# Delta rule of a two-layer trunk: the diagonal blocks leave packed in one transfer, and their inverses come back compact

## The chip, the core and the metric

The kernel runs on one core of a Trainium2 chip. The metric is the device time of one execution in microseconds (us). All arithmetic is 32-bit. Engines are named as in the profile: PE is TensorE, DVE is VectorE, ACT is ScalarE, POOL is GpSimd, SP is SyncE.

## What is computed

A trunk of two layers works on 512 tokens of width 2048. The part that matters is the gated delta rule of the first layer: eight heads, 512 tokens in chunks of 64. Each chunk needs the solution of a unit lower triangular system.

```python
n_mat = jnp.where(strict, jnp.einsum('bhnid,bhnjd->bhnij', k_beta, k) * gamma, 0.0)
rhs = jnp.concatenate([v * beta[..., None], k_beta * jnp.exp(decay)[..., None]], axis=-1)
sol = lax.linalg.triangular_solve(eye + n_mat, rhs, left_side=True, lower=True, unit_diagonal=True)
...
v_new = u_i - jnp.einsum('bhcd,bhde->bhce', w_i, state)
o = jnp.einsum('bhcd,bhde->bhce', qd_i, state) + jnp.einsum('bhij,bhje->bhie', qk_i, v_new)
```

## The kernel before

**The stream of chunks.** The whole program is one stream of weight chunks (1024 rows of output by input, 512 KB each). SP loads a chunk into one of four raw slots when the slot's last chunk has been split (`load`, L314: it waits on `lo_ready`). ACT copies it to a rounded high half (`split`, L420), DVE subtracts that to get the low half (`split`, L1222), and PE multiplies (`chunk`, L819): four groups of six matmuls of 128x512, in which high and low halves of weights and input are paired (L837 to L839). PE waits for the chunk's low half before the first group.

**Rounds and places.** The first projection takes eight rounds of 16 chunks (`ab_round`). Round 0 projects heads 0 and 1. Rounds 1 to 4 project the next ones and at the same time run the delta rule of the two heads that the round before projected; rounds 1 to 3 are one loop, round 4 is written out. A round has 64 places, one behind each group of six matmuls: place 4c+k stands in chunk c behind group k. The steps of the delta rule (`D_HOPS`, called `tr`, `dk`, `qb`, `e0` and so on) are dealt to the places by `weighted`, in proportion to a table of replies (`D_REPLY`, L123) between a first and a last place (L126). At its place PE runs the step's matmuls, and ACT and DVE run their part of the same step in their own order of instructions, where the splits, the convolutions of the projected values and the gates stand too. So an engine that waits in a step holds up everything behind it, splits included.

**The steps.** `begin` squares q (ACT). `tr` transposes k; ACT squares and scales it (L474, L480), DVE scales it (L1339). `dk` makes decays and k times k; DVE turns them into the triangular matrix `n_t` (L1345 to L1351, counter `nt`). `qb` makes q times k and transposes v: PE waits for `nt` and for the gated v (`s21`, L899 and L900). The values v of a round are convolved and gated in chunks 0 to 2 of the next round (`evacuate`); the last gate of v stands in chunk 2, group 3.

**The blocks.** The matrix of each 128 tokens and head holds eight diagonal blocks of 16 by 16, 64 blocks in all. In `qb` ACT issues eight transfers that write them to DRAM (L485: 16 partitions, 8 pieces of 64 bytes in each), `e0` reads them back with one block to a partition (L499), `e1` and `e2` invert them on DVE, `e3` writes the inverses to DRAM (L502), and `e4` issues 16 transfers that lay them, and their transposes, on the diagonals of `inv` and `inv_t` (L507, L508), which POOL has cleared. PE has nothing to do in `e0` to `e4`. `p4` (L907 to L915) is the first PE step that needs the inverses; `y4`, `p5` and `y5` double the block size twice, `uw` applies the result, and `r0` to `s7` run the recurrence over the eight chunks of 64.

**Places of before**: tr 12, dk 16, qb 21, e0 23, e1 24, e2 27, e3 29, e4 31, p4 33, y4 34, p5 36, y5 37, uw 39, r0 41, then one step to a place up to s7 56, and ft 60.

## Time and profile before

| | |
|---|---|
| median of 3 runs | 2554.77 us (2553.47 to 2555.37) |
| profiled execution | 2554.72 us, its span 2552.9 us |
| PE busy | 2414.9 us, 95% of the span |
| DVE busy | 1295.5 us, 51% |
| ACT busy | 800.9 us, 31% |
| share of the last chain: PE, DVE, issue, DMA | 81%, 8%, 6%, 2% |
| mean granted clock of PE | 0.977 of full speed |

Busy shares are means over stages with different limits. Matmuls overlap in the records (one lasts 0.39 us, and the next starts 0.23 us behind it), so 95% busy still leaves room for waits. A stretch is read by what PE waits for in it. Four stretches of about 136 us, from 124.7 us on, are rounds 1 to 4.

### The profile page before, as it was taken

The numbers are of one execution on the slowest core, as the hardware profiler recorded it, in microseconds if no ns is written. First come the engines' busy times: TensorE is split into PE (matmuls) and PEld (weight loads), VectorE is DVE, ScalarE is ACT, GpSimd is POOL, SyncE is SP. The second block draws the span as 40 slices with busy tenths as digits, with TensorE's granted clock in tenths as the row PEclk, the third lists the DMA queues.
The fourth block names the chain that finished last, engine by engine and source line by source line (L and its number), as shares of the span: only waits on it lengthen the run. The fifth ranks groups of instructions, "written<-read, shape, count | busy, mean of one in ns | idle before, by whom it ended". The sixth has DMA issues, their size and how long they took to land.

```text
span 2552.9 us, 29609 instructions
## 1 busy us (share of the span) xinstructions
PE 2414.9 (95%) x11620; PEld 1999.6 (78%) x11620; DVE 1295.5 (51%) x1713; ACT 800.9 (31%) x1344; POOL 264.9 (10%) x190
## 2 busy tenths in 40 slices
PE   7989989898999999999999899999999999999986
PEld 6768778787877778888877778888888888887765
DVE  5555545563555647553364684433433344433746
ACT  4223323232434436442243342212212222322341
POOL 3010101010101101001130230000000000011304
PEclk9999999998999999999999999999999999999997
DMA  6522323243343433453312223233333332332212
GB/s 171 92 64 56 72 59 68 61 68 61 86 107 91 83 74 109 139 190 92 98 58 66 91 62 111 83 99 99 99 99 99 99 99 83 109 97 83 75 55 77
DMA packets 237421, 228.75 MB, mean 90 GB/s; under 512 B 23313, under 2 KB 230673, under 8 KB 237329
## 3 DMA queue, kind: packets, MB, share of 16 engines
q1 hardware_dynamic: 222720, 225.38, 32.2%
q10 hardware_dynamic: 14608, 2.10, 0.5%
q8 instruction: 63, 1.03, 0.2%
q14 instruction: 30, 0.24, 0.0%
HBM read 222.46 MB, written 4.98 MB: 89 GB/s over the span
## 4 chain that ended last, share of the span: by engine, by line
PE 81%; DVE 8%; issue 6%; DMA 2%; ACT 2%; ACTq 2%; POOL 0%; SPq 0%; DVEq 0%; POOLq 0%
PE acc L837 22%; PE acc L839 21%; PE acc L838 21%; PE acc L1132 2%; PE acc L1133 2%; PE acc L1137 2%; DVE weights_lo L1222 1%; DVE work L1701 1%; PE m L915 1%; DMA diagonal_blocks<-work 1%; PE m L983 1%; PE m L1163 1%; PE m L949 1%; PE m L921 1%; PE m L936 1%
## 5 line engine op out<-in xcount | busy, mean ns | idle before, releaser
L837 PE MATMUL acc<-input_hi,weights_hi 128*128 128x512 f32 (+1 forms) x2848 | 1129.4, 397 | 50.4 <-DVE weights_lo L1222 40.4
L839 PE MATMUL acc<-input_hi,weights_lo 128*128 128x512 f32 (+1 forms) x2848 | 1104.4, 388 | 0.0
L838 PE MATMUL acc<-input_lo,weights_hi 128*128 128x512 f32 (+1 forms) x2848 | 1103.5, 387 | 0.0
L1222 DVE TENSOR_TENSOR weights_lo<-weights_raw,weights_hi 128x1024 fp32r<-128x1024 f32 x400 | 537.9, 1359 | 394.0 <-ACT weights_hi L420 392.5
L837 PEld LDWEIGHTS acc<-input_hi,weights_hi 128*128 128x128 f32 x2848 | 541.0, 190 | 173.6 <-DVE weights_lo L1222 39.8
L420 ACT ACTIVATE weights_hi<-weights_raw 128x1024 fp32r<-128x1024 f32 x400 | 417.3, 1056 | 677.9 <-PE acc L839 540.9
L839 PEld LDWEIGHTS acc<-input_hi,weights_lo 128*128 128x128 f32 x2848 | 540.0, 190 | 109.8
L838 PEld LDWEIGHTS acc<-input_lo,weights_hi 128*128 128x128 f32 x2848 | 541.4, 190 | 102.5 <-issue 1.9
L1934 POOL TENSOR_TENSOR work<-work 128x512 f32<-128x512 f32 x56 | 72.5, 1294 | 428.2 <-ACT work L711 424.2
L1870 POOL TENSOR_TENSOR small<-small 128x4 f32<-128x4 f32 (+1 forms) x20 | 25.5, 1274 | 842.6 <-DVE small L1443 388.5
L1638 DVE COPY work<-acc 128x512 f32<-128x512 f32 x64 | 41.6, 687 | 134.0 <-PE acc L839 120.8
L711 ACT ACTIVATE work<-work 128x512 f32<-128x512 f32 x60 | 37.0, 633 | 196.0 <-DVE work L1638 196.0
L1942 POOL TENSOR_TENSOR residual<-residual,work 128x512 f32<-128x512 f32 x52 | 83.2, 1618 | 59.4 <-DVE work L1659 59.4
L1132 PE MATMUL acc<-input_hi,weights_hi 128*128 128x512 f32 x192 | 78.3, 408 | 6.5 <-DVE input_hi L1666 6.5
L1797 DVE TENSOR_TENSOR work<-acc,rstd_rows 128x512 f32<-128x512 f32 x32 | 20.6, 686 | 122.9 <-PE acc L839 122.9
L1133 PE MATMUL acc<-input_hi,weights_lo 128*128 128x512 f32 x192 | 77.7, 405 | 0.0
L1930 POOL MEMSET work<- 128x512 f32 x4 | 2.1, 524 | 666.7 <-DVE work L1824 647.8
L1466 DVE SCALAR_TENSOR_TENSOR work<-work,parameters 128x511 f32<-128x511 f32 (+2 forms) x72 | 53.5, 743 | 4.9 <-DVE work L1463 1.0
L1137 PE MATMUL acc<-input_lo,weights_hi 128*128 128x512 f32 x192 | 53.5, 402 | 0.0
L1659 DVE SCALAR_TENSOR_TENSOR work<-work,parameters,m 128x512 f32<-128x512 f32 x64 | 45.9, 737 | 11.2 <-PE m L816 11.2
L559 ACT ACTIVATE work<-m,small 128x128 f32<-128x128 f32 (+3 forms) x64 | 33.2, 523 | 55.2 <-DVE small L1433 55.2
L1132 PEld LDWEIGHTS acc<-input_hi,weights_hi 128*128 128x128 f32 x192 | 37.9, 198 | 15.2 <-issue 7.1
(257 smaller groups left out, 2042.9 us busy)
## 6 DMA issues: line engine op xcount, KB each, us to landing
weights_raw<-in_ab_w_in SPq DMA_DIRECT2D x128, 512.0 KB, 5.2
weights_raw<-in_c_w_in SPq DMA_DIRECT2D x128, 512.0 KB, 3.9
weights_raw<-in_m_w_kv SPq DMA_DIRECT2D x32, 512.0 KB, 3.4
weights_raw<-in_ab_w_out SPq DMA_DIRECT2D x32, 512.0 KB, 4.7
weights_raw<-in_m_w_q SPq DMA_DIRECT2D x32, 512.0 KB, 3.4
weights_raw<-in_c_w_out SPq DMA_DIRECT2D x32, 512.0 KB, 4.1
residual<-in_x SPq DMA_DIRECT2D x32, 256.0 KB, 5.2
weights_raw<-in_m_w_o SPq DMA_DIRECT2D x16, 512.0 KB, 3.4
```

The source lines that it names most:

```text
L420: act.activation(w_hi[:, s * CW:(s + 1) * CW], raw[:, c * CW:(c + 1) * CW], ACT.Copy)\
L837: pe.matmul(out, w_hi[:, o:o + P], hi(kt), start=kt == 0, stop=False)
L838: pe.matmul(out, w_hi[:, o:o + P], lo(kt), start=False, stop=False)
L839: last = pe.matmul(out, w_lo[:, o:o + P], hi(kt), start=False, stop=kt == last_kt)
L1132: pe.matmul(bank(p0 + n, j), w_hi[:, o:o + P], H_hi[:, x], start=kt == 0, stop=False)
L1133: pe.matmul(bank(p0 + n, j), w_lo[:, o:o + P], H_hi[:, x], start=False, stop=False)
L1137: last = pe.matmul(bank(p0 + n, j), w_hi[:, o:o + P], H_lo[:, x], start=False, stop=kt == KT - 1)
L1222: TTO(w_lo[:, s * CW:(s + 1) * CW], raw[:, c * CW:(c + 1) * CW], w_hi[:, s * CW:(s + 1) * CW].bitcast(F32), ALU.subtract).then_inc(lo_read ...
L1466: STT(out=dst[:, k:T], in0=conv_in[:, 0:T - k], scalar=tap(3 - k), in1=dst[:, k:T], op0=ALU.mult, op1=ALU.add).then_inc(*EV.did(f"c{sec}{n ...
L1659: STT(out=yt(k), in0=yt(k), scalar=pcol(post, layer * KT + k), in1=M[1], op0=ALU.mult, op1=ALU.mult)\
L1934: pool.tensor_tensor(acc_sq, acc_sq, sqt[:, (k % 2) * T:(k % 2 + 1) * T], ALU.add)\
L1942: pool.tensor_tensor(xt(k), xt(k), yt(k), ALU.add).then_inc(*(NG if r < 3 else FG).did(f"x{k}"))
```

## The change

- **Packing.** Behind `n_t` in step `dk`, DVE masks the diagonal blocks into the tile `diagonal` (it is `inv`) and sums over the eight block columns, so that 128 partitions of 128 numbers (`blk_out`) hold all blocks. A new constant `blocks` is the mask.
- **The way out** is one transfer on SP's queue ahead of the load of chunk 8 (it waits for counter `blk`), with pieces of 512 bytes. ACT's eight transfers of `qb` are gone.
- **The DRAM layout changes sides**: `e0` now reads 64 by 16 pieces of 64 bytes, and `e3` writes 64 by 32 pieces of 64 bytes; `e4` is two transfers of 128 by 512 bytes into `blk_back`.
- **Spreading.** A new step `e5` lets DVE multiply the compact inverses with the mask into `inv` (`t16`) and `inv_t` (`tt16`). PE's `p4` waits for `t16` in place of the transfers, `y4` for `tt16`. POOL's two clears are gone.
- **Places.** The steps are dealt from 4 to 61, with a few other weights; `begin` moves from chunk 2 to chunk 0. Places now: tr 4, dk 9, qb 14, e0 17, e1 19, e2 22, e3 24, e4 26, e5 28, p4 29, y4 31, p5 33, y5 34, uw 36, r0 38, s0 39, and on with gaps of one or two to s7 57 and ft 61.

```diff
-D_REPLY = {"tr": 7.0, "dk": 8.0, "qb": 3.0, "e0": 3.0, "e1": 3.5, "e2": 4.0, "e3": 3.0, "e4": 3.5, "p": 1.7, "y": 3.0, "uw": 3.0,
+D_REPLY = {"tr": 7.0, "dk": 8.0, "qb": 4.5, "e0": 2.5, "e1": 3.3, "e2": 3.5, "e3": 2.7, "e4": 3.2, "e5": 1.5, "p": 1.7, "y": 3.0, "uw": 3.0,
...
-D_SLOTS, B_SLOTS = weighted(D_HOPS, 12, 60, D_REPLY), weighted(B_HOPS, 18, 63, B_REPLY)
+D_SLOTS, B_SLOTS = weighted(D_HOPS, 4, 61, D_REPLY), weighted(B_HOPS, 18, 63, B_REPLY)
...
-        diagonal = lambda t, b: t[16 * b:16 * b + 16, :].rearrange("p (t n) -> p t n", n=P)[:, :, 16 * b:16 * b + 16]
-        spilled = lambda b: dram["blocks"][8 * b:8 * b + 8, :].rearrange("t (j i) -> j t i", i=BASE)
-        solved = lambda b, w: dram["inverses"][8 * b:8 * b + 8, 256 * w:256 * w + 256].rearrange("t (r c) -> r t c", c=BASE)
+        by_partition = lambda rows: rows.rearrange("r (b n) -> b r n", n=P)
+        solved = lambda w: by_partition(dram["inverses"][16 * w:16 * w + 16, :])
+        diagonal, blk_out = inv, prod[:, 768:896]
+        blk_back = prod[:, 512:768]
...
+                    if 1 <= like <= 4 and j == 2:
+                        sp.wait_ge(*GV("blk", like - 1 + n))
+                        sp.dma_start(by_partition(dram["blocks"]), blk_out).then_inc(blocks_out, 16)
...
                 elif name == "qb":
-                    act.wait_ge(*GV("nt", i))
-                    for b in range(8):
-                        act.dma_start(spilled(b), diagonal(n_t, b)).then_inc(blocks_out, 16)
...
                 elif name == "e0":
-                    act.wait_ge(blocks_out, 128 * i + 128)
-                    act.dma_start(blk_n, dram["blocks"][:, :]).then_inc(blocks_in, 16)
+                    act.wait_ge(blocks_out, 16 * i + 16)
+                    act.dma_start(blk_n.rearrange("q (r c) -> q r c", c=BASE),
+                                  dram["blocks"].rearrange("r (q c) -> q r c", c=BASE)).then_inc(blocks_in, 16)
                 elif name == "e3":
...
-                    act.dma_start(dram["inverses"][:, :], prod[0:64, 0:512]).then_inc(inverse_out, 16)
+                    act.dma_start(dram["inverses"].rearrange("r (q c) -> q r c", c=BASE),
+                                  prod[0:64, 0:512].rearrange("q (r c) -> q r c", c=BASE)).then_inc(inverse_out, 16)
                 elif name == "e4":
...
-                    act.wait_ge(*GG("clear", i))
-                    for b in range(8):
-                        act.dma_start(diagonal(inv, b), solved(b, 0)).then_inc(inverse_in, 16)
-                        act.dma_start(diagonal(inv_t, b), solved(b, 1)).then_inc(inverse_in, 16)
+                    for w in range(2):
+                        act.dma_start(blk_back[:, w * P:(w + 1) * P], solved(w)).then_inc(inverse_in, 16)
                 elif name[0] == "p":
...
+                    if name == "p4":
+                        act.wait_ge(*GV("tt16", i))
...
                 elif name == "uw":
...
-                    if c == 2:
+                    if c == (0 if like <= 4 else 2):
...
                 elif name[0] == "p":
...
                     if name == "p4":
-                        pe.wait_ge(*GV("qk", i))
-                        pe.wait_ge(inverse_in, 256 * i + 256)
+                        pe.wait_ge(*GV("t16", i))
...
                 elif name[0] == "y":
...
+                    if name == "y4":
+                        pe.wait_ge(*GV("tt16", i))
...
-                    TTO(n_t, flat(m23), gam, ALU.mult).then_inc(*GV.did("nt"))
+                    then(TTO(n_t, flat(m23), gam, ALU.mult), "nt")
+                    by_block = lambda x: x.rearrange("p (t b c) -> p t b c", t=8, b=8)
+                    then(TTO(by_block(diagonal), by_block(n_t),
+                             c_("blocks").unsqueeze(1).unsqueeze(3).broadcast_to([P, 8, 8, BASE]), ALU.mult))
+                    dve.tensor_reduce(blk_out.rearrange("p (t c) -> p t c", t=8),
+                                      diagonal.rearrange("p (t b c) -> p t c b", t=8, b=8), axis=AX.X, op=ALU.add)\
+                        .then_inc(*GV.did("blk"))
                 elif name == "qb":
...
+                elif name == "e5":
+                    dve.wait_ge(inverse_in, 32 * i + 32)
+                    own = c_("blocks").unsqueeze(1).unsqueeze(3).broadcast_to([P, 8, 8, BASE])
+                    for w, (dst, tag) in enumerate(((inv, "t16"), (inv_t, "tt16"))):
+                        TTO(dst.rearrange("p (t b c) -> p t b c", t=8, b=8),
+                            blk_back[:, w * P:(w + 1) * P].rearrange("p (t c) -> p t c", t=8).unsqueeze(2).broadcast_to([P, 8, 8, BASE]),
+                            own, ALU.mult).then_inc(*GV.did(tag))
                 elif name[0] == "y":
...
-                pool.memset(inv, 0.0).then_inc(*GG.did())
-                pool.memset(inv_t, 0.0).then_inc(*GG.did("clear"))
...
-        dram["blocks"] = nc.dram_tensor("diagonal_blocks", (64, BASE * BASE), F32, kind="Internal").ap()
-        dram["inverses"] = nc.dram_tensor("block_inverses", (64, 2 * BASE * BASE), F32, kind="Internal").ap()
+        dram["blocks"] = nc.dram_tensor("diagonal_blocks", (BASE, 64 * BASE), F32, kind="Internal").ap()
+        dram["inverses"] = nc.dram_tensor("block_inverses", (2 * BASE, 64 * BASE), F32, kind="Internal").ap()
```

On DVE, in rounds 1 to 3, behind the step that makes `n_t` (`work<-m,work 128x1024`) up to the second gate of z, before:

```order
L1351 TENSOR_TENSOR work<-m,work 128x1024 [waits delta_vec]
L1486 ISA
L1488 ISA [waits chunk_used]
L1488 TENSOR_TENSOR residual<-acc,rstd_rows 128x512
L1488 ISA
L1488 TENSOR_TENSOR residual<-acc,rstd_rows 128x512
L1221 REGISTER_ALU
L1222 TENSOR_TENSOR weights_lo<-weights_raw,weights_hi 128x1024 [waits hi_ready]
L1496 SCALAR_TENSOR_TENSOR residual<-work,residual 128x512 [waits z_act]
L1495 REGISTER_ALU
L1496 SCALAR_TENSOR_TENSOR residual<-work,residual 128x512 [waits z_act]
```

and with the change, where the rows at L1357 and L1359 are the packing and L1490 is the last gate of v, for which PE's step `qb` waits:

```order
L1355 TENSOR_TENSOR work<-m,work 128x1024 [waits delta_vec]
L1306 REGISTER_ALU
L1357 TENSOR_TENSOR work<-work,constants 128x1024 [waits delta_vec]
L1306 REGISTER_ALU
L1359 TENSOR_REDUCE work<-work 128x128 [waits delta_vec]
L1489 REGISTER_ALU
L1490 SCALAR_TENSOR_TENSOR work<-work 128x512 [waits evac_act]
L1225 REGISTER_ALU
L1226 TENSOR_TENSOR weights_lo<-weights_raw,weights_hi 128x1024 [waits hi_ready]
L1363 REGISTER_ALU
L1364 TENSOR_TENSOR work<-m,work 128x1024 [waits delta_mm]
```

The packing now stands between `n_t` and the gate of v; before, that gate lay two chunks earlier, and the two products with the gate z (L1488 and L1496), which stand behind `n_t` in the listing before, come later.

On ACT, in rounds 1 to 3, step `e3` and the start of `e4`, before: the write of the inverses and the first four of the 16 transfers that lay them on the diagonals (L507 for `inv`, L508 for `inv_t`).

```order
L502 DMA block_inverses<-work 64x512 [waits delta_vec]
L505 ISA [waits inverse_out]
L507 DMA work<-block_inverses 16x8x16 [waits delta_pool]
L508 DMA work<-block_inverses 16x8x16
L507 DMA work<-block_inverses 16x8x16
L508 DMA work<-block_inverses 16x8x16
```

With the change, from the second activation on the gate z (L579) to the end of `e4`; L424 is a split:

```order
L578 REGISTER_ALU
L579 ISA [waits acc_free]
L579 ACTIVATE work<-residual 128x512
L500 DMA work<-diagonal_blocks 64x16x16 [waits blocks_out]
L423 REGISTER_ALU [waits raw_in2]
L424 ACTIVATE weights_hi<-weights_raw 128x1024 [waits chunk_used]
L423 REGISTER_ALU [waits raw_in3]
L424 ACTIVATE weights_hi<-weights_raw 128x1024 [waits chunk_used]
L503 REGISTER_ALU
L504 DMA block_inverses<-work 64x32x16 [waits delta_vec]
L509 DMA work<-block_inverses 128x1x128 [waits inverse_out]
L509 DMA work<-block_inverses 128x1x128
```

The read of the blocks (L500) now stands behind the activations on the gate z, which wait for DVE (`acc_free`), ahead of the splits of chunks 6 and 7, and the 16 transfers have become two. The split of chunk 8 follows them.

## Rows read from the trace of the kernel before

**Rows 1.** Who waited for whom, whole span; engine, line, releaser: us, times, longest.

```profile
PE m L915 <- DMA work<-block_inverses: 28.0, 4, 7.5
```

**Rows 2.** PE timeline, rounds 1, 4: start us, us, instruction [idle before, releaser].

```profile
124.66 0.39 PE L837 MATMUL acc<-input_hi,weights_hi 128*128 128x512 f32 x1
...
142.34 0.38 PE L889 MATMUL m<-constants,work 128*128 128x128 f32 x2
...
150.64 0.49 PE L895 MATMUL m<-constants,small 128*128 128x128 f32 x2
...
161.96 0.48 PE L902 MATMUL m<-work 128*128 128x128 f32 x2 [0.65 <-DVE work L1351]
...
164.63 0.47 PE L837 MATMUL acc<-input_hi,weights_hi 128*128 128x512 f32 x1
...
181.88 0.49 PE L837 MATMUL acc<-input_hi,weights_hi 128*128 128x512 f32 x1 [2.05 <-DVE weights_lo L1222]
...
192.38 3.78 PE L915 MATMUL m<-work 128*128 128x128 f32 x16 [7.50 <-DMA work<-block_inverses]
...
568.43 0.38 PE L902 MATMUL m<-work 128*128 128x128 f32 x1 [0.51 <-DVE work L1351]
...
584.42 0.79 PE L837 MATMUL acc<-input_hi,weights_hi 128*128 128x512 f32 x1 [4.86 <-DVE weights_lo L1222]
...
602.29 0.98 PE L915 MATMUL m<-work 128*128 128x128 f32 x3 [6.63 <-DMA work<-block_inverses]
```

**Rows 3.** Timeline of ACT and of its DMA queue, round 1.

```profile
167.30 2.17 ACT L491 ACTIVATE work<-m,small 128x128 f32<-128x128 f32 x8 [2.56 <-issue]
171.09 0.52 ACTq L499 DMA_DIRECT2D work<-diagonal_blocks  x1
...
180.65 0.47 ACTq L502 DMA_DIRECT2D block_inverses<-work  x1
183.01 0.31 ACTq L507 DMA_DIRECT2D work<-block_inverses  x1
...
190.53 0.45 ACTq L508 DMA_DIRECT2D work<-block_inverses  x1
```

**Rows 4.** Timeline of DVE, rounds 0 to 1.

```profile
130.03 0.68 DVE L1461 TENSOR_TENSOR work<-acc,rstd_rows 128x512 f32<-128x512 f32 x1
...
134.59 1.22 DVE L1222 TENSOR_TENSOR weights_lo<-weights_raw,weights_hi 128x1024 fp32r<-128x1024 f32 x1
...
149.36 1.23 DVE L1339 TENSOR_TENSOR work<-m,small 128x1024 f32<-128x1024 f32 x1 [1.02 <-ACT work L480]
...
154.63 1.23 DVE L1345 TENSOR_TENSOR work<-m,small 128x1024 f32<-128x1024 f32 x1 [2.82 <-PE m L897]
...
160.60 1.23 DVE L1351 TENSOR_TENSOR work<-m,work 128x1024 f32<-128x1024 f32 x1
...
173.96 0.16 DVE L1359 TENSOR_SCALAR work<-work 64x8 f32<-64x8 f32 x1
...
177.66 0.68 DVE L1318 TENSOR_REDUCE work<-work 64x64 f32<-64x512 f32 x1
```

**Rows 5.** DMA issues, 160-195 us: tensors, queue, count, KB, median us to landing.

```profile
weights_raw<-in_ab_w_in SPq DMA_DIRECT2D x4, 512.0 KB, 4.7
...
block_inverses<-work ACTq DMA_DIRECT2D x1, 128.0 KB, 2.3
work<-diagonal_blocks ACTq DMA_DIRECT2D x1, 64.0 KB, 2.1
```

**Rows 6.** DMA queue, packets, MB, share of 16 engines; 185.9-186.4 us, then 37-41 us.

```profile
q10 hardware_dynamic: 402, 0.02, 53.3%
...
q1 hardware_dynamic: 1062, 0.07, 16.9%
```

**Rows 7.** Stretches: busy us (count) per engine, granted clock, DMA share, GB/s.

```profile
192.30:197.90 5.60, 5.51 (x21) 5.13 (x22) 2.95 (x4) 1.70 (x2) 0.00 (x0) 0.50 0.37 93
...
583.70:590.30 6.60, 5.88 (x14) 4.62 (x15) 6.19 (x16) 0.35 (x1) 0.00 (x0) 0.50 0.60 65
```

More of the change, by code:

```diff
@@ L62 @@
 for _name, _width in (("ident", P), ("cumsum", P), ("suffix", P), ("half0", P), ("half1", P), ("causal", P),
-                      ("levels", len(LEVELS) * P), ("ones", 1), ("cos", T), ("sin", T)):
+                      ("levels", len(LEVELS) * P), ("blocks", P // BASE), ("ones", 1), ("cos", T), ("sin", T)):
     CONST[_name] = (_at, _at + _width)
@@ L102, in last @@
         return self.sem, self.i * self.book.get("/", 0) + self.n
-D_HOPS = (["tr", "dk", "qb", "e0", "e1", "e2", "e3", "e4"] + [f"{x}{s}" for s in (4, 5) for x in ("p", "y")]
+D_HOPS = (["tr", "dk", "qb", "e0", "e1", "e2", "e3", "e4", "e5"] + [f"{x}{s}" for s in (4, 5) for x in ("p", "y")]
           + ["uw"] + [f"{x}{c}" for c in range(T // CH) for x in ("r", "s")] + ["ft"])
@@ L1576, in ab_round @@
                         continue
-                    if c == 2:
+                    if c == (0 if like <= 4 else 2):
                         reply("begin", i)
@@ L1969, in shape_constants @@
                                   for s in LEVELS], axis=1))
+    put("blocks", np.arange(P)[:, None] // BASE == np.arange(P // BASE)[None, :])
     put("ones", 1.0)
```

## Prediction

> **What bounds the kernel now.** I read the list of waits first: in the rounds of the delta rule PE waits for the returned inverses four times, 28.0 us in all [rows 1]. Then PE's timeline. Round 1 starts at 124.66, and 78 matmuls later, at 142.34, stands `tr`; so one matmul takes 17.68/78 = 0.227 us, and a place (six of them) 1.36 us [rows 2]. I write t for the time since the round's start. `tr` is at t = 17.7, `qb` at 37.3, `p4` at 67.7 [rows 2]. Steps cost PE: `tr` 8.30 less four places 2.9; `dk` 11.32 less 0.65 of wait and five places 3.9; `qb` 2.7 (161.96 to 164.63) [rows 2]. Of `p4`'s 67.7, 34 places take 46.2 and three steps 9.8 (with switching); 11.7 is waiting: 0.65 for `nt`, about 3 in two pieces for low halves that come late, 7.5 for the inverses [rows 2]. After it the clock is down: the stretch from 192.3 to 197.9 shows 0.50, the 1.2 GHz level, after 7.5 us without a matmul, and costs about half its 5.6 us, 2.7 us [rows 7]. In round 4 `p4` comes 33.9 us behind `qb` instead of 30.4, with a wait of 4.9 us for a low half ahead of it [rows 2]. The goal is thus set by one chain, from `nt` through the blocks and back, not by PE's work.
>
> **What the change does to PE's cover.** Let me count, for each round, the wait at `qb` plus the time from `qb` to `p4` less the places between (each place is work that must be done anyway). Before, 12 places: 0.65 + 30.4 - 16.3 = 14.8 us, in round 4 0.5 + 33.9 - 16.3 = 18.1 us. With the change there are 15 places, 20.4 us.
>
> **The chain with the change, step by step** (t, rounds 1 to 3):
> - `tr` at place 4: t = 5 x 1.36 = 6.8. DVE scales k by 149.36 + 1.2 = 8.3 us after `tr` starts [rows 2, 4]: t = 15.0. Then DVE still owes the second half of v, from 130.03 to 134.59 = 4.6 us [rows 4], and a split of 1.2: t = 20.8.
> - `dk` at place 9: PE at 13.6 + 2.9 = 16.5; DVE can begin 4.0 us later (154.63 less 150.64) at 20.5 [rows 2, 4], so it begins at 20.8, and `nt` is done 7.2 us later (161.83 less 154.63) [rows 4]: t = 28.0.
> - Packing: the masked product has the size of L1351, 1.2 us [rows 4]. The sum reads 1024 numbers to a partition; the nearest row reads 512 in 0.68 us [rows 4]; between 0.7 and 1.4, taken 1.2, since it doubles the numbers. t = 30.4.
> - The last gate of v, 0.7, stands behind it: t = 31.1. PE is at `qb` (place 14) at 20.4 + 2.9 + 3.9 = 27.2 and **waits 3.9 us** there instead of 0.65. Before, the gate of v had been done two chunks earlier. This is the new wait, and behind it on PE stand `qb` and all chunks from 4 on.
> - After 3.9 us without a matmul I take the clock to be down at `qb`, as after 4.9 us of wait in round 4, where the stretch from 583.7 to 590.3 shows 0.50 [rows 2, 7]. `qb` then takes about 5.0 instead of 2.7: PE's product is done at t = 36.2.
> - ACT scales v (2.2 us [rows 3]) and splits chunk 5 (1.1, like DVE's 1.2 [rows 4]); DVE splits it (1.2), takes z in two pieces (0.65 each); ACT's second activation on z ends 0.6 behind: t = 42.6, where `e0` is issued. The blocks left at 30.4 and, at 2.1 us as a 64 KB transfer [rows 5], had long landed at 33; what the one transfer saves is **hidden** behind ACT's queue. SP's wait for `blk` delays nothing: the load of chunk 8 behind it waits for the split of chunk 4, which stands behind the packing on DVE anyway (t = 32.2).
> - `e0` reads 1024 pieces of 64 bytes where it read 64 of 1 KB in 2.1 us [rows 5]. The trace has two prices for such pieces. From 185.9 to 186.4 us 402 packets of them went in 0.5 us, 1.2 ns each, while from 37 to 41 us a single load of 64-byte pieces ran at 4.0/1062 = 3.8 ns each, with its engines busy for 16.9% only [rows 6]. The first has the small DRAM tensor of this step as source, so I take it: 1.2 us for 1024 pieces, 2.8 to land, 3.4 beside the load of chunk 9. The other end is 6.0. Landed: t = 46.0.
> - `e1` takes 2.6, a split 1.2, the gates of z 1.3 (two of 0.65, they stood outside this stretch before), `e2` 4.0 (from the row at 173.96 to the issue at 180.65 both took 6.7 [rows 3, 4]): t = 55.1. Chunks 6 and 7 wait for their low halves by 1 us each, as before; `p4` is behind them.
> - `e3` writes 2048 pieces; it took 2.3 us with 64 [rows 5]. By the same two prices 2.4 or 7.7 us are added, less 0.7 for the data it had: taken 4.0, ends 3 and 9.3: t = 59.1. `e4`: two issues in place of 16, which took from 183.01 to 191.0 = 8.0 us, and `p4` starts 1.4 behind the last [rows 2, 3]; now 0.5 for one issue and 2.2 to land, while the split of chunk 8 (ACT 1.1 behind the issues, DVE 1.2) ends at t = 62.4. `e5`'s first product, 1.2: `t16` at **t = 63.6**.
>
> From `qb` (31.1) to `p4` (63.6) are 32.5 us. The count: 3.9 + 32.5 - 20.4 = 16.0 us, against 14.8. From `nt` to `p4` it was 30.6 us (161.83 to 192.38) and becomes 35.6: `e0` is issued 14.6 us behind `nt` instead of 9.3 (171.09), +5.3; its pieces +0.5; a split and two gates of z between `e1` and `e2` +2.5; the write's pieces +1.7; the return with issue and spreading 4.5 instead of 9.4, -4.9 [rows 2 to 4].
>
> **The sum.** Rounds 1 to 3: 3 x 1.2 = +3.6 us. Round 4: its extra 3.3 us before came from blocks leaving beside a load and late low halves; the new transfer leaves in a gap, but `e0` runs beside a longer load, taken +0.7: 16.7 - 18.1 = -1.4 us. The wait at `p4` is about 4.5 us now against 7.5, so I take 0.25 us less of low clock in each round, -1 us. In total +1.2 us. POOL's two clears and their wait cost nothing: POOL waits for others there. The later steps keep gaps of one or two places, in which PE did not wait before; nothing is taken for them. Profiled execution 2554.72 + 1.2, which also is the median to 0.1 us: **2556 us**.
>
> Here a rule pulls the other way. The issue of 16 transfers of 8 KB took 8.0 us of ACT's queue, 0.48 each [rows 3]. The Trainium skill (DMA: Bandwidth & Descriptors, Rules for kernel authors) says to coalesce many small transfers into one large one, since below 64 KB overhead is most of what is paid. By it, two transfers for 16 would be the whole story.
>
> **Rivals.**
> - *The clock holds at `qb`, or the wait there stays short.* For it: PE waited 2.05 us at 181.88 with no price in the next matmuls [rows 2]. Then 2.3 us less in each round: 2556 - 9 = 2547.
> - *Small pieces at the slow price.* `e0` +2.6, `e3` +5.1, on the chain with nothing to hide them: 7.7 x 4 = +31, 2587. It decides from about 2 ns to a piece upward (+8 us). Against it: the 402 packets. For it: the slow load is the only single transfer of 2048 pieces in the trace.
> - *DVE is crowded in chunks 1 to 3.* The convolution of v, `tr`, `dk`, the packing and three splits share 31 us there. DVE arrives at `dk` 0.3 us behind PE's product, so any delay ahead of it (a tap, a late high half) goes straight through `nt`, the gate and `qb`. At 2.2 us in each round, half of v's 4.6, the time is 2556 + 9 = 2565.
> - *The saved issue comes through whole.* The issue's 7.0 us less the spreading's 1.2, in four rounds, 23 us: 2533. It needs `e0` issued when the blocks land, which the two activations ahead of it speak against. This is the case of the rule on coalescing.
>
> **Chances.** Forecast 0.36, clock holds 0.22, slow pieces 0.14, crowded DVE 0.22, whole issue 0.06. The cases spread by a few us each. About 0.2%, 5 us, is what a measurement of this kernel can tell from no change. Faster (below 2549.7): 0.18 + 0.06 + 0.04 from the forecast's own spread = 0.28. Slower (above 2559.9): 0.14 of slow pieces, 0.14 of crowded DVE, 0.06 of the forecast's = 0.34. Same: 0.38. The range goes from 2542 (clock holds and each transfer 1 us cheaper) to 2582 (short of the slow pieces in full).
>
> **What would show it.** In the profile after: PE's wait at `qb` for the gate of v, 3 to 4 us, and a stretch at 0.50 behind it; the read of the blocks issued 9 to 12 us behind its landing in DRAM; its landing 3 us and the write's 4 us, 6 and 9 if pieces are slow; a wait at `p4` of 4 to 5 us for DVE instead of a transfer. The forecast is wrong if PE does not wait at `qb`, if either small-piece transfer lands outside 2.2 to 5 us, or if new waits appear behind `p4`.

## The result and the profile after

| | us | span of the profiled execution | granted clock |
|---|---|---|---|
| before, median of 5 runs beside it (2551.65 to 2555.37) | 2554.2 | 2552.9 | |
| after, median of 5 runs (2564.9 to 2575.41) | 2572.26 | 2565.0 | 0.975 |

The ratio is 1.0066, with a 95% interval of 1.0049 to 1.0083: the changed kernel is slower by about 0.7%. The profiled execution took 2566.76 us; it is one of the two shortest of the five, so it shows about 12 us of the 18. The number lies inside the range of 2542 to 2582; the forecast of 2556 missed it by 16 us, and by 11 in the profiled execution. The likeliest class of the forecast was "same" (0.38); this is its "slower", to which it gave 0.34.

TensorE's waits in the four rounds (115 to 700 us), kernel after; columns as in [rows 1]:

```profile
PE m L917 <- DVE work L1386: 21.5, 4, 7.3
PE m L905 <- DVE work L1490: 20.2, 4, 5.1
PE acc L840 <- DVE weights_lo L1226: 11.9, 7, 3.8
PE m L949 <- DVE work L1404: 2.1, 4, 0.5
```

The first line answers to [rows 1]: the wait at `p4` fell from 28.0 to 21.5 us. The second is new: the wait at `qb` for the last gate of v, 20.2 us where the four rows at L902 held 2.5. Together these two steps wait 41.7 us instead of 30.5. The waits for low halves fell from 15.0 to 11.9. Each round also got a wait of 0.5 at L949 that was not there.

The same places on TensorE's timeline, rounds 1 and 4, beside [rows 2] (a count such as x7 is of the matmuls in the stretch shown). Round 1 starts at 123.25:

```profile
155.26 0.80 PE L905 MATMUL m<-work 128*128 128x128 f32 x2 [5.12 <-DVE work L1490]
...
188.37 1.86 PE L917 MATMUL m<-work 128*128 128x128 f32 x7 [5.07 <-DVE work L1386]
...
594.40 0.50 PE L840 MATMUL acc<-input_hi,weights_hi 128*128 128x512 f32 x1 [3.75 <-DVE weights_lo L1226]
...
611.79 2.48 PE L917 MATMUL m<-work 128*128 128x128 f32 x10 [7.33 <-DVE work L1386]
```

A stretch of the kernel after, columns as in [rows 7] (length, busy time of five engines, then the granted clock):

```profile
155.26:158.90 3.64, 3.64 (x18) 3.64 (x19) 1.08 (x1) 0.00 (x0) 0.00 (x0) 0.53 0.30 71
```

After 5 us without a matmul the clock is at its 1.2 GHz level while `qb` runs; from 571.8 to 577.0, in round 4, it is 0.50. Now VectorE, from the masked block (L1355) to the split behind the gate, and what it does later:

```profile
149.96 1.22 DVE L1355 TENSOR_TENSOR work<-m,work 128x1024 f32<-128x1024 f32 x1
151.22 1.22 DVE L1357 TENSOR_TENSOR work<-work,constants 128x1024 f32<-128x1024 f32 x1
152.47 1.89 DVE L1359 TENSOR_REDUCE work<-work 128x128 f32<-128x1024 f32 x1
154.27 0.94 DVE L1490 SCALAR_TENSOR_TENSOR work<-work 128x512 f32<-128x512 f32 x1
155.13 1.21 DVE L1226 TENSOR_TENSOR weights_lo<-weights_raw,weights_hi 128x1024 fp32r<-128x1024 f32 x1
...
169.81 0.17 DVE L1369 TENSOR_SCALAR work<-work 64x8 f32<-64x8 f32 x1 [3.98 <-DMA work<-diagonal_blocks]
...
185.96 1.23 DVE L1226 TENSOR_TENSOR weights_lo<-weights_raw,weights_hi 128x1024 fp32r<-128x1024 f32 x1 [5.77 <-ACT weights_hi L424]
187.10 2.35 DVE L1386 TENSOR_TENSOR work<-work,constants 128x1024 f32<-128x1024 f32 x2
```

And ScalarE with its queue, beside [rows 3]; L500 is `e0`, L504 `e3`, L509 `e4`:

```profile
165.38 1.23 ACT L579 ACTIVATE work<-residual 128x512 f32 x2 [2.34 <-DVE residual L1505]
166.00 0.68 ACTq L500 DMA_DIRECT2D work<-diagonal_blocks  x1
...
179.09 0.61 ACTq L504 DMA_DIRECT2D block_inverses<-work  x1
182.90 1.78 ACTq L509 DMA_DIRECT2D work<-block_inverses  x2
184.87 1.06 ACT L424 ACTIVATE weights_hi<-weights_raw 128x1024 fp32r<-128x1024 f32 x1 [16.06 <-issue]
```

What the reader is to see: the inverses' 16 issues have become two, 1.78 us, and `p4` starts 5.5 us behind the first of them, where it took 9.4. But `e0`, whose source VectorE had packed at 154.36 and SyncE had issued from 154.39 to 155.13, is issued at 166.00, behind two activations on z that wait 2.3 us for VectorE.

### The profile page after: what moved, and what is told of

Read it like the earlier page. It is cut to its first block, busy times and chain, and to the rows that moved or that the text cites. A ratio compares the mean times of both kernels' runs of the same rounds, so it can differ in the third digit from the quotient of the medians.

```text
span 2565.0 us, 29538 instructions
## 1 busy us (share of the span) xinstructions
PE 2419.1 (94%) x11620; PEld 2005.3 (78%) x11620; DVE 1315.2 (51%) x1729; ACT 799.5 (31%) x1344; POOL 262.1 (10%) x182
## 4 chain that ended last, share of the span: by engine, by line
PE 77%; DVE 9%; issue 6%; ACT 3%; DMA 2%; SPq 1%; POOL 0%; ACTq 0%; DVEq 0%; POOLq 0%
PE acc L840 20%; PE acc L841 20%; PE acc L842 20%; PE acc L1136 2%; PE acc L1137 2%; PE acc L1141 2%; DVE weights_lo L1226 1%; DVE work L1718 1%; PE m L917 1%; SPq L350 1%; DMA work<-diagonal_blocks 1%; PE m L987 1%; PE m L905 1%; PE m L1167 1%; PE m L953 1%
## 5 line engine op out<-in xcount | busy, mean ns | idle before, releaser
L424 ACT ACTIVATE weights_hi<-weights_raw 128x1024 fp32r<-128x1024 f32 x400 | 417.6, 1057 | 657.8 <-PE acc L842 536.5
L562 ACT ACTIVATE work<-m,small 128x128 f32<-128x128 f32 (+3 forms) x64 | 33.2, 524 | 55.2 <-DVE small L1450 55.2
```

Of the source, the lines that this page charges most:

```text
L424: act.activation(w_hi[:, s * CW:(s + 1) * CW], raw[:, c * CW:(c + 1) * CW], ACT.Copy)\
```

## The experiments

The kernel before was run again beside each group of experiments; its medians there were 2552.9 to 2554.3, and the ratios are against them. Times are medians in us. The waits are those of one profiled execution of each kernel, which can lie some us off its median (e5: 2548.1 for 2553.9; e9: 2551.2 for 2555.3).

| | change to which kernel | time | ratio (95%) | wait at `qb` / `p4`, four rounds |
|---|---|---|---|---|
| after | | 2572.3 | 1.0066 (1.0049 to 1.0083) | 20.2 / 21.5 |
| e1 | after, packing behind the gate | 2565.3 | 1.0047 (1.0033 to 1.0060) | 13.8 / 20.3 |
| e2 | after, places as before | 2555.0 | 1.0006 (0.9993 to 1.0018) | 2.4 / 11.1 |
| e3 | before, compact return alone | 2542.5 | 0.9949 (0.9935 to 0.9964) | 2.5 / 18.3 |
| e4 | before, packed way out alone | 2558.5 | 1.0015 (1.0006 to 1.0024) | 2.4 / 29.1 |
| e5 | after, tanh and gate early | 2553.9 | 0.9994 (0.9985 to 1.0003) | 6.7 / 18.4 |
| e6 | e5, `e0` one place earlier | 2537.0 | 0.9924 (0.9910 to 0.9937) | 6.7 / 21.7 |
| e7 | e3, new places | 2547.0 | 0.9963 (0.9949 to 0.9977) | 6.5 / 20.4 |
| e8 | e7, early gate, `e5` weighs 7: `p4` at 30, `e0` at 16 | 2533.6 | 0.9916 (0.9903 to 0.9930) | 5.6 / 13.9 |
| e9 | e1, GpSimd's product later | 2555.3 | 1.0010 (0.9997 to 1.0022) | 7.4 / 20.2 |
| e10 | e6, `e5` weighs 7: `p4` at 31 instead of 29 | 2522.6 | 0.9888 (0.9874 to 0.9903) | 5.7 / 9.0 |
| e11 | e8, `e5` weighs 10: `p4` at 31 | 2525.6 | 0.9898 (0.9884 to 0.9912) | 5.6 / 7.5 |

### The change taken apart: e2, e3, e4, e7

e2, the whole change with the places of before:

```diff
-D_SLOTS, B_SLOTS = weighted(D_HOPS, 4, 61, D_REPLY), weighted(B_HOPS, 18, 63, B_REPLY)
+D_SLOTS, B_SLOTS = weighted(D_HOPS, 12, 60, D_REPLY), weighted(B_HOPS, 18, 63, B_REPLY)
...
-                    if c == (0 if like <= 4 else 2):
+                    if c == 2:
```

> The changed kernel with its steps dealt to places 12 to 60, and begin in chunk 2, as before the change; packing, transfers and spreading stay. Theory (the placement costs, the transfers gain): v has been gated two chunks earlier, so PE waits at qb for n_t alone, under 1 us; p4 comes at 62 to 64 us of the round instead of 67.7 before the change; time 2530 to 2545, under both kernels. Rival (the packing and the small pieces cost more than the 14 saved issues, wherever the steps stand): 2555 to 2575.

Measured 2554.96: the earlier places cost 15 to 17 us of the changed kernel, and what is left of the change neither gains nor loses. The wait at `qb` is back to 0.6, and `p4` waits 11.1 us in all. But low halves are waited for 29.3 us, ahead of `p4` (up to 10.2 us in one place). VectorE shows the split stretched, and the next behind the substitution:

```profile
175.17 3.16 DVE L1226 TENSOR_TENSOR weights_lo<-weights_raw,weights_hi 128x1024 fp32r<-128x1024 f32 x1
188.75 1.21 DVE L1226 TENSOR_TENSOR weights_lo<-weights_raw,weights_hi 128x1024 fp32r<-128x1024 f32 x1
```

TensorE stood for the second one, and the wait for the inverses had only moved ahead of `p4`:

```profile
190.09 0.79 PE L840 MATMUL acc<-input_hi,weights_hi 128*128 128x512 f32 x1 [5.96 <-DVE weights_lo L1226]
198.13 2.29 PE L917 MATMUL m<-work 128*128 128x128 f32 x9 [3.11 <-DVE work L1386]
```

The substitution (`e1` and `e2`), behind which that split stands, had itself waited for the blocks. `e0`, issued at 170.52, landed only 11.7 us later (7.4, 9.9 and 16.0 in the other rounds; 3.8 to 6.3 in the kernel after):

```profile
work<-diagonal_blocks ACTq DMA_DIRECT2D x1, 64.0 KB, 11.7
```

SyncE waits for `blk` ahead of the load of chunk 8. In the kernel after that wait is 39.3 us in the four rounds, and in round 1 no load is late by it, as the load's slot comes free at the same time; with the old places it is 115.5 us, and then three loads of 512 KB go out within 4 us, at 169.32, 170.40 and 172.59, around `e0`. Before, the loads went out at 152.29, 166.17 and 174.21. So e2 also holds back loads, which neither the packing nor the pieces ask for by themselves. That the three loads make the read slow is argued from these times; no run moved SyncE's wait alone.

e3, the return alone (`e3`, `e4`, `e5` as in the change; blocks leave by 8 transfers; places 12 to 60):

```diff
...
-    for b in range(8):
-        act.dma_start(diagonal(inv, b), solved(b, 0)).then_inc(inverse_in, 16)
-        act.dma_start(diagonal(inv_t, b), solved(b, 1)).then_inc(inverse_in, 16)
+    for w in range(2):
+        act.dma_start(blk_back[:, w * P:(w + 1) * P], solved(w)).then_inc(inverse_in, 16)
```

> The kernel before with the return's half of the change alone: inverses written as 2048 pieces of 64 bytes, two compact transfers back, DVE spreads them in a step e5; blocks leave in eight transfers as before, places as before. Theory: from the write's issue to p4 it takes 11.7 us before and 3.7 + 4.5 = 8 us now, so each round gains 3 to 4 us and the time is 2537 to 2545. Rival (64-byte pieces eat the gain): 2550 to 2560.

e4, the way out alone: packing on VectorE, one transfer by SyncE (between the loads of chunks 8 and 9, where e2 has it ahead of chunk 8's), `e0` from 64-byte pieces; return and places as before:

```diff
...
-    for b in range(8):
-        act.dma_start(spilled(b), diagonal(n_t, b)).then_inc(blocks_out, 16)
+    sp.wait_ge(*GV("blk", like - 1 + n))
+    sp.dma_start(by_partition(dram["blocks"]), blk_out).then_inc(blocks_out, 16)
```

> The kernel before with the half on the way out alone: DVE packs behind n_t, one transfer of SP's queue (between the loads of chunks 8 and 9), read back as 1024 pieces of 64 bytes; inverses come back in 16 transfers as before, places as before. Theory: from n_t to the blocks' arrival 12.1 us before, now 3.1 + 2.6 + 4.4 = 10.1 us plus queueing, so 0 to 2 us gained in a round, and the time is 2545 to 2557. Rival (DVE's 3.1 us delay splits and z, and PE pays for them): 2557 to 2570.

The halves go opposite ways: the return gains 11 us, faster than both kernels, and the way out loses 4 to 5. They do not add up to e2, which is 8 to 11 us slower than their sum (by medians, by ratios); the loads that e2 holds back are the difference that the traces show.

The loss of e4 is not in the blocks' arrival. Counted from the start of the masked block (163.37 in e4, 160.60 before), `e0` is issued at 6.7 us instead of 10.5; its read lands in 4.3 us (4.3 to 6.9 over the rounds) instead of 2.1 [rows 5], and the blocks are there at 11.0 instead of 12.6, in all four rounds 1.5 to 2.8 us sooner. But VectorE begins `e1` at 14.5 instead of 13.4 (at 14.4 in the later rounds, for 14.0, 13.6 and 17.1). Ahead of it stands a split, and beside the split a product of GpSimd's; DMA issues first (the last number being us to landing), then both engines in e4:

```profile
work<-diagonal_blocks ACTq DMA_DIRECT2D x1, 64.0 KB, 4.3
174.44 2.40 POOL L1906 TENSOR_TENSOR work<-work,constants 128x1024 f32<-128x1024 f32 x1 [6.33 <-DVE work L1366]
174.75 3.16 DVE L1228 TENSOR_TENSOR weights_lo<-weights_raw,weights_hi 128x1024 fp32r<-128x1024 f32 x1
177.83 0.16 DVE L1371 TENSOR_SCALAR work<-work 64x8 f32<-64x8 f32 x1
```

The split takes 3.16 us instead of 1.23 in each of the four rounds (3.23 in the last); e9 below shows what such a pair does to each other. From the masked block to `p4` it is 33.2, 32.4, 32.4 and 35.0 us, against 31.8, 31.9, 31.5 and 35.1 before: 2.6 us more in all. So what the packed way out won on ScalarE's queue was taken back on VectorE. No run removes that split's delay alone, so its share of the 4 to 5 us is argued.

On the return the write of the inverses lands in 3.8 us (3.3 to 3.8) instead of 2.3 in e3, and there it is affordable,

```profile
block_inverses<-work ACTq DMA_DIRECT2D x1, 128.0 KB, 3.8
```

since two issues take the place of sixteen.

e7, the return alone at the places of the change (the lines of e2 the other way round, in e3):

> The kernel with only the compact return, and the places moved as in the change (4 to 61, begin with chunk 0); the way out of the blocks is the old one and nothing is packed. Theory A (the earlier places cost little by themselves; what they cost in the changed kernel is the packing ahead of the gate): the wait at qb is 1.8 us (0.7 for the gate, and the masked block 1.0 behind TensorE's arrival), 4 x 1.1 us more than with the old places, about 2547 us. Theory B (the earlier places cost what they did in the changed kernel against its sister with the old places, 17 us, whatever is packed): 2560 us.

Measured 2546.96, and 1.69, 1.70, 1.69 and 1.45 us at `qb`. Earlier places by themselves cost 3.6 us against e3, by the ratios, whose intervals overlap. Most of what they cost in the changed kernel comes with the packing that then stands ahead of the gate.

e7 also tells what the 64-byte pieces cost `e0` at its new place, as it reads the same 64 KB there in pieces of 1 KB. It is issued at 165.21, 0.9 us behind a load of 512 KB (164.33), as in the kernel after (166.00 and 164.83), and lands no sooner:

```profile
work<-diagonal_blocks ACTq DMA_DIRECT2D x1, 64.0 KB, 3.9
```

The four rounds are 3.9, 4.1, 4.1 and 5.9 us, against 3.8, 4.3, 4.4 and 6.3 with small pieces; in e3, and in e8 where the read stands 5 us behind the load, the pieces of 1 KB land in 2.1. So the place beside a load accounts for nearly all of the slow landing in the kernel after, and the pieces for 0.4 us at most. Where the read follows SyncE's load by 0.7 us (e6: 4.2 to 7.5), no run reads in larger pieces, and what the pieces cost there stays open.

### The gate of v: e1, e9, e5

e1: the packing behind the gate of v in VectorE's program.

```diff
                     then(TTO(n_t, flat(m23), gam, ALU.mult), "nt")
-                    by_block = lambda x: x.rearrange("p (t b c) -> p t b c", t=8, b=8)
...
-                        .then_inc(*GV.did("blk"))
                 elif name == "qb":
+                    by_block = lambda x: x.rearrange("p (t b c) -> p t b c", t=8, b=8)
...
+                        .then_inc(*GV.did("blk"))
                     dve.wait_ge(*GM("qb", i))
```

> The changed kernel with one thing moved: DVE's packing (masked product and sum, 1.2 + 1.9 us) stands in step qb behind the last gate of v, where it stood in dk ahead of that gate. Theory (the new wait at qb and its low clock are most of the loss, because the packing stands ahead of the gate of v): PE's wait at qb falls from 5.1 to about 1 us, the low stretch behind it goes, the blocks are read some 4 to 5 us earlier, and the time falls by 15 to 30 us, to 2538 to 2555. Rival (the chain through the small pieces sets the time wherever the packing stands): p4 comes at the same time in the round and the time stays within 5 us of the changed kernel's.

Measured 2565.28, and the wait at `qb` fell only from 5.1 to 4.1 us in three rounds (1.6 in the fourth). The packing was gone from ahead of the gate, yet the gate was done only 1 us sooner. VectorE's timeline in e1:

```profile
150.46 2.84 DVE L1490 SCALAR_TENSOR_TENSOR work<-work 128x512 f32<-128x512 f32 x1
153.22 1.21 DVE L1226 TENSOR_TENSOR weights_lo<-weights_raw,weights_hi 128x1024 fp32r<-128x1024 f32 x1
```

GpSimd's timeline in e1, and in the kernel after:

```profile
150.41 2.34 POOL L1910 TENSOR_TENSOR work<-work,constants 128x1024 f32<-128x1024 f32 x1 [14.17 <-DVE work L1355]
...
151.26 3.40 POOL L1910 TENSOR_TENSOR work<-work,constants 128x1024 f32<-128x1024 f32 x1 [14.16 <-DVE work L1355]
```

The gate, 0.69 us elsewhere, took 2.84 and ended 0.55 behind GpSimd's masked product, which the same masked block releases and which had begun 0.05 us earlier. In e1's fourth round the gate began 0.05 us ahead of GpSimd's product and took 0.69. In the kernel after VectorE's masked product began first (151.22), and GpSimd's lasted 3.40 us. e9 tests it by letting GpSimd's product start with the packed blocks:

```diff
-    pool.wait_ge(*GV(("nt", "qk")[s - 4], i))
+    pool.wait_ge(*GV(("blk", "qk")[s - 4], i))
```

> The kernel with the packing behind the gate of v, and one more edit: GpSimd's masked product c4 (L1910) waits for the packed blocks instead of for the masked block. In the kernel with the late packing this product ran from 150.41 to 152.75 and VectorE's gate of v, begun at 150.46, lasted 2.84 us instead of 0.69. Theory A (the two shut each other out while both read two operands from SBUF, and whoever began first goes first): without it the gate lasts 0.7 us, the wait at qb is 4.06 - 2.15 = 1.9 us in each of three rounds and unchanged 1.6 in the fourth, 6.5 us less and some slow clock, about 2557 us against 2565. Theory B (the gate is long for a reason of its own, for instance its place right behind another instruction): the gate stays at 2.84 us, 2565 us.

VectorE's timeline in e9:

```profile
152.96 0.69 DVE L1490 SCALAR_TENSOR_TENSOR work<-work 128x512 f32<-128x512 f32 x1
153.57 1.22 DVE L1226 TENSOR_TENSOR weights_lo<-weights_raw,weights_hi 128x1024 fp32r<-128x1024 f32 x1
```

The gate takes 0.69 us, `qb` waits 1.93, 1.91, 1.94 and 1.59 us, and the time is 2555.28: theory A. The two engines do not slow each other a little; one stands still. So says the Trainium skill (SBUF — State Buffer, 🔬 SBUF: two separate sides): a VectorE operation with two SBUF inputs and a GpSimd operation that reads SBUF take a shared port pair in turn, the first to start holding it for its whole instruction. The trace agrees: 2.84 for 0.69 us in e1, 3.40 for 2.34 in the kernel after. The operands are the condition there, and the trace of the kernel before bears it out: two products with one operand in PSUM (161.74, 1.28 us for both) ran beside GpSimd's (161.90, 2.37 us) without delay.

e5 takes the gate out of the way: its tanh on ScalarE and the gate on VectorE stand at the head of chunk 2, ahead of the reply to `dk` (VectorE's lines here, ScalarE's are alike with tanh_conv); the packing is where the change has it.

```diff
                     for k in range(4):
+                        if 1 <= like <= 4 and (c, k) == (2, 0):
+                            gate(it - 1, 2, 1)
                         for name in hops_at(names, slots, 4 * c + k, 4 * c + k + 1):
```

> The changed kernel with one pair of instructions in another place: ScalarE's tanh of v's second half and VectorE's gate of it stand at the start of chunk 2, ahead of the reply to dk, instead of behind it. Theory A (TensorE waits at qb for the gate because the gate stands behind the packing; with the gate gone from there only the masked block is awaited, 27.9 us after the round's start, where TensorE arrives at 26.9): the wait at qb falls from 5.1 to about 1.1 us in each of four rounds, the return to chunk work comes 4 us sooner, the transfers shift with it (e0 stands behind v_in, which stands behind qb's product), so the wait at p4 stays near 5; the slow-clock stretches behind qb go as well: 4 x 4.0 + about 10 = 26 us, 2546 us. Theory B (the wait only moves to p4, since the inverses come back when they come): p4 waits 9 us, time 2566 to 2572. Theory C (GpSimd's masked product, which starts with the packing, holds VectorE): the gate is no longer near it, the mask or the sum lasts longer, time as A.

Measured 2553.88, 18 us less than the kernel after. `qb` waits 1.78, 1.78, 1.78 and 1.37 us for the masked block itself, and `p4` 18.4 instead of 21.5 in all. The share that theory B predicted did not come at `p4`. Part of what was won went into low halves: 16.0 us of waits against 11.9, ahead of `p4`. That `qb` waits 1.8 us instead of 1.1 fits the 0.69 us of the gate, which now stands ahead of the masked block. Theory A, less 8 us of its 26. Of theory C the longer mask or sum did not come (1.22 and 1.94 us beside GpSimd's first product); a split behind them took 2.95 us beside its second.

### ScalarE's queue and the place of p4: e6, e10, e8, e11

e6, in e5: `e0` one place earlier, so ahead of the two activations on z.

```diff
+D_SHIFT = {"e0": -1}
+D_SLOTS = [s + D_SHIFT.get(n, 0) for n, s in zip(D_HOPS, D_SLOTS)]
```

> As the kernel with the early gate, and e0 one place earlier (16 instead of 17), so that ScalarE issues the transfer of the 64-byte pieces ahead of z's two activations, which wait for VectorE. Theory A (the order on ScalarE's queue sets when the blocks come in): e0 is issued 2.9 us sooner, the wait at p4 falls by as much, 4 x 2.9 = 12 us less than the kernel with the early gate alone, about 2535 us. Theory B (e0's issue then holds up the split of the next chunk, and TensorE waits there instead): no difference from the kernel with the early gate, 2546 us.

ScalarE and its queue in e6, beside 166.00 and 165.38 of the kernel after:

```profile
161.11 0.68 ACTq L502 DMA_DIRECT2D work<-diagonal_blocks  x1
165.63 1.23 ACT L581 ACTIVATE work<-residual 128x512 f32 x2 [3.73 <-DVE residual L1509]
```

2536.96, 17 us less than e5. `e0` is now issued before z's activations and no longer waits with them: 6.7 us behind the start of the masked block instead of 11.9. The time went, but not from the wait at `p4`, which rose from 18.4 to 21.7 us: the waits for low halves ahead of it fell from 16.0 to 2.6 us. The substitution began 4.2 us sooner (11.6 us behind the masked block's start instead of 15.8) and so did the splits behind it; `p4` was reached sooner, and the inverses too. At `p4` of round 4 e6 is 14.6 us ahead of e5; the two profiled spans differ by 8.3 us only, and what e5 made up behind the rounds stays open. Theory A on the time, wrong on the place.

With the inverses coming at a fixed distance behind the masked block (from `qb` to `p4` 28.7 us in round 1 of e6, and of e10 too), the last lever is `p4`'s place. e10, in e6; `dk` and the steps from `e1` to `e5` move one or two places ahead with it, as the weights are shared out anew:

```diff
-D_REPLY = {"tr": 7.0, "dk": 8.0, "qb": 4.5, "e0": 2.5, "e1": 3.3, "e2": 3.5, "e3": 2.7, "e4": 3.2, "e5": 1.5, "p": 1.7, "y": 3.0, "uw": 3.0,
+D_REPLY = {"tr": 7.0, "dk": 8.0, "qb": 4.5, "e0": 2.5, "e1": 3.3, "e2": 3.5, "e3": 2.7, "e4": 3.2, "e5": 7.0, "p": 1.7, "y": 3.0, "uw": 3.0,
```

> The whole change with the early gate and e0 ahead of z's activations, and a weight of 7 instead of 1.5 for e5, so that p4 is due at place 31 instead of 29. Theory A (the inverses come back at a fixed time after the masked block; chunk work fills the gap): two places of 1.36 us off the wait at p4 in each round, 4.8 to 2.1 us, 4 x 2.7 = 11 us and some slow clock, about 2524 us. Theory B (the 17 steps from p4 to the last state, now in 30 places instead of 32, are held up, or the next round's start is): 2530 to 2540 us.

2522.62, 30 us faster than the kernel before. `p4` waits 1.64, 1.56, 1.22 and 4.61 us. In rounds 1 to 3 TensorE keeps its clock behind `p4`, where [rows 7] and the kernel after (188.37 to 194.00) had 0.50 and 0.61; a stretch of e10:

```profile
180.90:186.50 5.60, 5.30 (x32) 4.64 (x33) 3.64 (x4) 1.98 (x2) 0.00 (x0) 1.00 0.28 77
```

In round 4, behind 4.61 us of waiting, it is 0.51.

The tail of the round did not suffer from its 30 places: L953 (L949 in the kernel after) waits 0.5 us a round as there.

e8 and e11, the same steps with the return alone: places 4 to 61, early gate, weights of `e5` 7 and 10 (`p4` at 30 and 31). By these weights `dk` stands at 8 and `e0` at 16 in both, so against e7 `e0` moves too, as in e6.

> The compact return alone, places 4 to 61, the early gate, and a weight of 7 for e5, which puts p4 16 places behind qb where it stood 12 (return only, old places). Theory A (27.7 us from the masked block to the inverses, against 12 places of 1.36 us, qb's own 2.5 us and the waits between: four more places of 1.36 us take up the 4.35 us of wait at p4, and qb waits 1 us): 4 x (4.35 - 0.4) = 16 us and some of the 27 us of slow clock behind p4 (at half speed worth half) off 2542.5, about 2520 us. Theory B (the splits between qb and p4 wait longer, as the issues of 8 small transfers stand ahead of them, and the tail of the round is pressed): 2535 to 2545 us.

> The compact return alone with places 4 to 61 and the early gate, and a weight of 10 instead of 7 for e5: p4 at place 31 instead of 30. Theory A: one place of 1.36 us off the wait at p4 (2.5, 3.0, 2.4, 6.0 us) in each round, 5 us, about 2528 us. Theory B (the tail of the round is pressed): 2534 us or more. Against the kernel with the whole change and p4 at the same place it tells what the packed way out is worth once nothing waits for it: by the sum of ScalarE's issues 3.7 us a round off its queue, but 3.1 us a round more on VectorE, so that neither should lead by over 5 us.

e8: 2533.6, where 2520 was expected by A. Its waits at `p4` were 2.5, 3.0, 2.4 and 6.0, not 0.4: the four more places (5.4 us) also took up waits for low halves between `qb` and `p4` (3.3 us in round 1 of e3, 1.1 in e8), and `p4` came 28.6 us behind `qb` instead of 27.6. e11: 2525.55, theory A. Against e10, with `p4` at the same place 31, the intervals overlap (0.9898 and 0.9888). So the packed way out is worth nothing that these runs can tell, once nothing stands behind it; nor does it cost anything then.

## Why the prediction was right or wrong

- **The wait at `qb` for the gate: right in kind, undersized.** 5.12, 5.10, 5.12 and 4.87 us against 3.9. The sum over 1024 numbers, bounded by 0.7 and 1.4 and taken as 1.2, took 1.89 (the nearest row had half as many numbers), and the gate 0.94 instead of 0.7, begun while GpSimd's product still ran. `nt` was done at t = 27.9 (28.0) and the masked product took 1.22 (1.2).
- **The clock at `qb`: right.** 0.53 and 0.50 behind the wait; the rival by which it holds is out.
- **What the queue hides: right.** `e0` was issued at t = 42.75 (42.6), 11.6 us behind the end of the packing; e6 shows that it was that queue. SyncE's wait for `blk` delayed no load, as said: chunk 8's went out at 156.53, behind a split that ended at 156.34. With the old places (e2) it does.
- **Small pieces: the landings nearly right, the cause of one wrong.** `e0` landed in 3.8, 4.3, 4.4 and 6.3 us (3.4), the write of `e3` in 3.8, 3.3, 3.4 and 3.9 (4.0). For the write the pieces cost 1.1 to 1.5 us, by e3 (3.8, 3.5, 3.3 and 3.3) against the kernel before (2.3, then 2.2). For `e0` the prediction added 0.7 us for pieces and 0.6 for the load beside it; e7, with pieces of 1 KB, landed in 3.9, 4.1, 4.1 and 5.9, so there it was the load. The slow price (6.0 and 9.3) is out; the 6.3 of round 4 lies beyond the 5 us that the prediction had set as its own limit, and e7 has 5.9 there without small pieces.
- **The last leg: too short.** From the issue of `e4` to `p4` 5.5 us in round 1 where 4.5 were taken: two issues took 1.78 us instead of 0.9 and put off the split that stands behind them. `p4` came at t = 65.1, not 63.6.
- **Round 4: the largest single miss, and with the wrong sign.** "Taken +0.7 ... 16.7 - 18.1 = -1.4 us". By the prediction's own count (wait at `qb`, plus time to `p4`, less 20.4) rounds 1 to 3 gave 17.8, 18.8 and 18.2 us for 16.0, which is 6.8 us over all three, by the sizes above; round 4 alone gave 4.87 + 39.1 - 20.4 = 23.6 for 16.7, another 6.9. `e0` landed 2.5 us later than in round 1, a low half was waited for 3.75 us, and the return stayed out until 610.42:

```profile
603.40 1.24 ACTq L509 DMA_DIRECT2D work<-block_inverses  x2
...
610.42 2.36 DVE L1386 TENSOR_TENSOR work<-work,constants 128x1024 f32<-128x1024 f32 x2 [3.36 <-DMA work<-block_inverses]
```

The loads beside it landed in 7.5 us (590 to 612 us), against 4.5 in round 1; before, they were as slow there (6.9). `e0` lands late in round 4 of e7 too, but in e3, with no load beside it, in 2.1 us as ever. So the slow loads delay a read issued beside them; that they delayed the return as well is argued. The count of before was 14.8, 14.8, 14.5 and 18.1; the difference of the sums is 78.4 - 62.2 = 16 us, of which round 4 has 5.5.
- **Later steps: "nothing is taken for them" missed 2 us** (0.53 at L949 in each round), and a new wait behind `p4` was one of the prediction's own signs of being wrong. The profiled spans differ by 12.1 us, less than these 18: the rounds start 1.4 us sooner; where the other 4 to 5 us went stays open.
- **The rival "saved issue comes through whole", 23 us.** Half of it is in e3: the return coalesced gains 11 us, with 1.8 us of issue for 8.0 on the chain. On the way out e4 loses 4 to 5 us, although the blocks arrive 1.5 to 2.8 us sooner: VectorE does the packing and then stands in a split beside GpSimd. The Trainium skill's rule to coalesce (DMA: Bandwidth & Descriptors, Rules for kernel authors) agrees with e3; in e4 what it saves is real and does not reach the time.
- **Rival "crowded DVE", 2565:** its place was right (what stands ahead of the gate is on the path), its mechanism not: the convolution kept up, `dk`'s reply began on time. It was the packing, and in e1 GpSimd.
- **Missed altogether:** that VectorE and GpSimd shut each other out, and that the cheap edits of e5 and e6 were there to be had. With them the same change is 0.8% faster than before instead of 0.7% slower, and 1.1% with `p4` two places later (e10).

## What to carry to other kernels

A reply put earlier in a hand-made order must not leave ahead of the next awaited result an instruction that could come after it, nor a transfer's issue behind instructions that wait for another engine: two such lines moved, and the place of `p4` behind them, turned this change from +18 to -30 us. Coalesce transfers where their issues are on the chain; where other engines must work for it, count that work, what it stands beside, and what waits behind the transfer on its new queue (in e2 SyncE stood 29 us a round ahead of a load). Before the pieces of a slow transfer are blamed, look for a load beside it. Test the two halves of a change apart: here one was worth 11 us, the other cost 5, and e10 and e11 show that it costs nothing once nothing waits behind it.

## What the runs showed of the hardware that was not expected

- VectorE's two-operand work from SBUF and GpSimd's stood still for each other: a gate of 0.69 us took 2.84 (e1), a split of 1.21 took 3.16 (e4, and e2, beside a product of GpSimd's from 174.85 to 177.25), GpSimd's product of 2.34 took 3.40 (after).
- A strided sum of 128x1024 down to 128x128 took 1.89 us (1.87 in e9, with GpSimd idle), where the product over the same elements took 1.22.
- ScalarE's issue took 0.61 to 0.68 us for a transfer cut into 64-byte pieces, 0.47 and 0.52 for the same transfers before [rows 3], and 1.78 for the two of 512-byte pieces in a row.
- A 64 KB read issued about 1 us behind a 512 KB load landed in 3.8 to 6.3 us in 64-byte pieces (after) and in 3.9 to 5.9 in 1 KB pieces (e7), against 2.1 with no load beside it (before, e3); among three loads within 4 us it took 11.7 (e2).
- A 128 KB write in 64-byte pieces landed in 3.3 to 3.9 us, in pieces of 2 KB in 2.2 to 2.3 (before).
